# Level products of a gated recurrence: from two column halves of the array to four column quarters

## What was changed

Every level product and the diagonal are cut into stationaries of 32 tokens, so that each writes one quarter of the array's columns (a quarter of the PSUM partitions). Level 0 (64 keys with the 64 queries behind them) becomes two products that move 64 columns each. Level 1 was two products of 64x64, and becomes two of 32x32, the only quarters that its mask uses. Levels 2 to 6 and the diagonal were two of 64x64 each, and become four of 32x32 each. A unit has 28 products where it had 15. The masked copies and all waits stay.

```diff
-        HALF = P // 2
+        HALF, QUART = P // 2, P // 4
...
                     if l == 0:
-                        eng.matmul(out[0:HALF, at + HALF:at + P], KL[:, u % 2, 0, 0:HALF],
-                                   QR[:, u % 2, 0, HALF:P], start=True, stop=True, skip_group_check=True)
-                        continue
-                    for c in (0, HALF):
-                        eng.matmul(out[c:c + HALF, at + c:at + c + HALF], KL[:, u % 2, l, c:c + HALF],
-                                   QR[:, u % 2, l, c:c + HALF], start=True, stop=True, skip_group_check=True)
-                for c in (0, HALF):
-                    mm = eng.matmul(bank[3][c:c + HALF, 3 * P + c:3 * P + c + HALF],
-                                    kT[:, h, b * P + c:b * P + c + HALF],
-                                    projT[:, HQ + h, b * P + c:b * P + c + HALF], start=True, stop=True,
+                        tiles = [(k, HALF, HALF) for k in (0, QUART)]
+                    elif l == 1:
+                        tiles = [(k, k + QUART, QUART) for k in (0, HALF)]
+                    else:
+                        tiles = [(k, k, QUART) for k in range(0, P, QUART)]
+                    for k, q, w in tiles:
+                        eng.matmul(out[k:k + QUART, at + q:at + q + w], KL[:, u % 2, l, k:k + QUART],
+                                   QR[:, u % 2, l, q:q + w], start=True, stop=True, skip_group_check=True)
+                for k in range(0, P, QUART):
+                    mm = eng.matmul(bank[3][k:k + QUART, 3 * P + k:3 * P + k + QUART],
+                                    kT[:, h, b * P + k:b * P + k + QUART],
+                                    projT[:, HQ + h, b * P + k:b * P + k + QUART], start=True, stop=True,
                                     skip_group_check=True)
```

## The computation

```python
def step(state, xs):
    qb, kb, vb, bb = xs
    rel = bb[:, :, :, None, :] - bb[:, :, None, :, :]
    decay = jnp.exp(jnp.where(causal[:, :, None], rel, -jnp.inf))
    scores = jnp.einsum('bhtd,bhsd,bhtsd->bhts', qb, kb, decay)
    o_intra = jnp.einsum('bhts,bhsv->bhtv', scores, vb)
    o_inter = jnp.einsum('bhtd,bhdv->bhtv', qb * jnp.exp(bb), state)
    b_last = bb[:, :, -1:, :]
    k_dec = kb * jnp.exp(b_last - bb)
    new_state = state * jnp.exp(b_last[:, :, 0, :, None]) + jnp.einsum('bhsd,bhsv->bhdv', k_dec, vb)
    return new_state, o_intra + o_inter
```

## Where the time went without the edit

| what | value |
|---|---|
| time, median of 3 runs | 3594.2 us (3591.22 to 3595.65) |
| the profiled execution | 3594.43 us, its span 3592.7 us |
| TensorE matmul busy | 3440.7 us, 96% |
| VectorE busy | 1609.1 us, 45% |
| ScalarE busy | 1269.8 us, 35% |
| GpSimd busy | 1377.1 us, 38% |
| level products and diagonal (L1716, L1720, L1723) | 960 instructions, 10.8 + 33.8 + 11.2 us busy |

### Profiler output for the unedited kernel

One profiled execution on the slowest core, in us unless ns is written; L12 is line 12 of the kernel. 1 busy time (PEld: TensorE's weight loads), 2 busy tenths in 40 slices (PEclk: granted clock), 3 DMA queues, 4 the chain that ended last, 5 costly groups with the idle time before them and its releaser, 6 DMA issues. The chain is left out here.

```text
span 3592.7 us, 46022 instructions
## 1 busy us (share of the span) xinstructions
PE 3440.7 (96%) x16548; PEld 2714.9 (76%) x16548; DVE 1609.1 (45%) x2782; ACT 1269.8 (35%) x2154; POOL 1377.1 (38%) x599
## 2 busy tenths in 40 slices
PE   8999999899999999999999999999999899999998
PEld 6888766688878887766788877757888677568886
DVE  4441344644244433354644154764331447743312
ACT  3222346422232223255322244463222343642223
POOL 3444322244434443322344433304444433134444
PEclk9999999999999999999999999999999999999999
DMA  5333321133323333211233332102333321013332
GB/s 177 94 97 97 110 65 40 61 99 94 97 82 96 99 94 117 83 54 42 81 98 94 97 116 67 65 19 77 99 94 97 121 78 50 34 59 95 97 95 98
DMA packets 86335, 308.09 MB, mean 86 GB/s; under 512 B 11157, under 2 KB 11669, under 8 KB 84798
## 3 DMA queue, kind: packets, MB, share of 16 engines
q1 hardware_dynamic: 86206, 306.37, 27.0%
HBM read 301.59 MB, written 4.74 MB: 85 GB/s over the span
## 5 line engine op out<-in xcount | busy, mean ns | idle before, releaser
L329 POOL TENSOR_TENSOR wL<-ring,wH 128x1024 fp32r<-128x1024 f32 (+1 forms) x519 | 1267.5, 2442 | 2151.7 <-ACT wH L319 2055.3
L281 PE MATMUL bank<-hH,wH 128*128 128x512 f32 x2448 | 966.8, 395 | 11.0 <-DVE yT L756 4.8
L283 PE MATMUL bank<-hH,wL 128*128 128x512 f32 x2448 | 955.4, 390 | 0.0
L282 PE MATMUL bank<-hL,wH 128*128 128x512 f32 x2448 | 955.0, 390 | 0.0
L319 ACT ACTIVATE wH<-ring 128x1024 fp32r<-128x1024 f32 (+1 forms) x525 | 550.9, 1050 | 1127.8 <-PE bank L283 939.5
L281 PEld LDWEIGHTS bank<-hH,wH 128*128 128x128 f32 x2448 | 461.1, 188 | 115.7 <-issue 6.3
L283 PEld LDWEIGHTS bank<-hH,wL 128*128 128x128 f32 x2448 | 460.6, 188 | 97.4
L282 PEld LDWEIGHTS bank<-hL,wH 128*128 128x128 f32 x2448 | 461.2, 188 | 94.3 <-issue 1.4
L281 PE MATMUL bank<-guH,wH 128*128 128x512 f32 x1248 | 493.0, 395 | 2.3 <-ACT early L1152 1.4
L283 PE MATMUL bank<-guH,wL 128*128 128x512 f32 x1248 | 487.4, 391 | 0.0
L282 PE MATMUL bank<-guL,wH 128*128 128x512 f32 x1056 | 410.9, 389 | 0.0
(11 more groups left out here) (292 smaller groups left out, 3914.9 us busy)
## 6 DMA issues: line engine op xcount, KB each, us to landing
ring<-in_w SPq DMA_DIRECT2D x376, 512.0 KB, 3.5
ring<-in_down SPq DMA_DIRECT2D x96, 448.0 KB, 3.3
ring<-in_down SPq DMA_DIRECT2D x48, 512.0 KB, 3.5
ring<-in_next SPq DMA_DIRECT2D x16, 512.0 KB, 3.5
mix<-in_table SPq DMA_DIRECT2D x2, 2560.0 KB
mix<-spread SPq DMA_DIRECT2D x4, 768.0 KB, 6.4
mix<-row SPq DMA_DIRECT2D x1, 2560.0 KB
spread<-mix SPq DMA_DIRECT2D x1, 2560.0 KB, 7.6
```

What stands on the lines that cost most here:

```text
L281: eng.matmul(out, a, hi, start=first, stop=False)
L282: eng.matmul(out, a, lo, start=False, stop=False)
L283: return eng.matmul(out, b, hi, start=False, stop=last)
L329: eng.tensor_tensor(l[:, 0:width], ring[:, n % NSLOT, 0:width], h[:, 0:width], ALU.subtract).then_inc(w_lo, 1)
```

## A guess before measuring

TensorE was taken as the bound, with VectorE slack to spare: 0.36 us saved in each of 32 units, 11.5 us, less a little where another engine ends last, gives 10.5 us, so 3584 us, range 3576 to 3601.

## Timing with the edit

Run time stayed within half a per cent, down by 0.29%.

| what | before | after |
|---|---|---|
| time, median | 3593.66 us (13 runs) | 3581.68 us (13 runs) |
| ratio after to before | | 0.9971, 95% interval 0.9964 to 0.9978 |
| span of the profiled execution | 3592.7 us | 3578.1 us |
| one block of level products and diagonal | 1.08 us, 30 instructions | 0.73 us, 56 instructions |

What follows compares the result with a forecast made beforehand.

Steps and rivals of the forecast that it cites:

- What bounds the stage: Second block's recurrence: TensorE, busy 20.00 of 20.00 us, bounds the run; shortening its work shortens the run while VectorE keeps slack.
- The block's new length: Level products and diagonal of each unit: 56 instructions at 10 to 15 ns take 0.56 to 0.84 us, likely 0.72.
- the prediction's only term beside the pace: Start of each unit's new block: some 0.05 us added to the time of its 56 instructions.
- What the halves were bound by: Each unit's block: half the stationary and mostly half the moving columns, priced together at 10 to 15 ns an instruction.
- VectorE's slack: Recurrence of the second block: VectorE's idle time, 0.77 us a unit, is larger than the 0.36 us saved per unit.
- 1 us for units in which another engine ends last: Units where another engine ends last: a little taken off the 11.5 us saving, leaving 10.5 us.
- The first block: Block entered at a low granted clock, 1.90 us: its pace follows the array's clock and not the issue of instructions.
- The way to a slower kernel: Each unit's block: weight loads keep starts about 28 ns apart; block 1.6 us, time 3611 us; slower given 0.16.

## Looking back

### Why the prediction was right, and where it missed

The main cause of the measured gain is this: a unit's level products and diagonal now run in four column quarters side by side, with both their stationaries and their moving operands cut to 32 columns, so that 56 instructions take 0.73 us where 30 took 1.08. A block saves 0.34 us (1075 - 735 ns), 10.9 us in 32 blocks, and the stages that hold them became 10.45 us shorter, with a measured gain of 10.4 us (ratio 0.9971). With the same 56 instructions ordered quarter after quarter the block took 1.69 us and the kernel was slower than before, 1.0044 of its time. That shows that the smaller products pay only when quarters work side by side.

**What bounds the stage.** The prediction took TensorE as the bound, since it was busy 20.00 of 20.00 us, and so each us taken from it as a us of the kernel. That held for most units: 0.95 us added to each block by the order alone made the stages 29.7 us longer (32 blocks: 30.4), 0.57 us added by issuing the block twice made them 17.4 us longer (32 blocks: 18.2).

**The block's new length.** It was put at 0.56 to 0.84 us, likeliest 0.72, from eight instructions elsewhere in the kernel that used four quarters and started 12 ns apart, and from the first block, which took 1.90 us at a low clock. It measured 0.73 us. That it came so close to 0.72 is in part luck. The starts of the 56 instructions span 609 ns, a mean distance of 609 / 55 = 11 ns, which is inside the 10 to 15 ns. But it is a mean of three stretches that the prediction didn't see: some 0.15 us for the 8 instructions of levels 0 and 1, which use two quarters each, then 7.9 ns an instruction, then 11 ns in levels 5, 6 and the diagonal. Another 0.13 us pass from the last start to the next group (735 - 609 ns), where the prediction's only term beside the pace was 0.05 us. And the eight instructions that gave 12 ns moved 64 columns: they started at 0, 8, 15, 20, 80, 86, 94 and 100 ns, two fours with a wait between, so that 12 ns was no steady pace. When all products of the change moved 64 columns, instructions started 14 ns apart and the block took 1.01 us, outside the 0.56 to 0.84.

**What the halves were bound by.** The prediction named half the stationary columns and mostly half the moving ones together and gave them one price. The runs take them apart. With the 15 products of before moving 32 columns instead of 64, the block stayed at 1.05 us: the 64-column stationaries held the pace at 58 ns a pair. With the 28 products of the change moving 64 columns instead of 32, it took 1.01 us: the moved columns held it at 14 ns an instruction. Either half of the cut alone is worth 0.03 to 0.06 us of the 0.34. By these two runs the 64-column loads allowed a pair every 58 ns and the 64 moved columns one instruction of a quarter every 56 ns, so both had to shrink for a gain. And four quarters had to work side by side: in one quarter alone, instructions of the final size start 31.6 ns apart, 29 ns for the larger ones before.

**VectorE's slack.** This is the step that missed: VectorE's idle time, 0.77 us a unit, was taken as larger than the saving everywhere. It is a mean, and at the end of a layer there is less. The sums of the decays are made two units ahead, so none are left to do behind block 13 and block 14 (counted from 0 to 15). Before the change TensorE went from block 13 to block 14 in 4.48 us and from 14 to 15 in 4.69 us, and VectorE, with no idle stretch in its timeline, needed 4.50 us for such a round (from one unit's masked copies to the next, 2293.78 to 2298.28). So the slack there was practically nothing and 0.19 us. The distances fell by only 4.48 - 4.36 = 0.12 us and 4.69 - 4.51 = 0.18 us, where most rounds gained 0.34. Timelines of VectorE there, before and after (from one unit's copies to the next 4.50 and 4.51 us), and of TensorE after (the first matmul rows are the last of the projection products):

```profile
2293.78 0.48 DVE L1876 COPY_PREDICATED mix<-mix,bank 128x64 f32<-128x64 int32 x2
...
2298.28 0.49 DVE L1876 COPY_PREDICATED mix<-mix,bank 128x64 f32<-128x64 int32 x2
```
```profile
2284.33 0.48 DVE L1878 COPY_PREDICATED mix<-mix,bank 128x64 f32<-128x64 int32 x2
...
2284.98 1.75 DVE L1878 COPY_PREDICATED mix<-mix,bank 128x64 f32<-128x64 int32 x6
...
2288.84 0.48 DVE L1878 COPY_PREDICATED mix<-mix,bank 128x64 f32<-128x64 int32 x2
```
```profile
2286.12 0.39 PE L282 MATMUL bank<-hL,wH 128*128 128x512 f32 x1
2286.34 0.39 PE L283 MATMUL bank<-hH,wL 128*128 128x512 f32 x1
2286.88 0.34 PE L1722 MATMUL bank<-mix 128*32 128x64 f32 x8
```

TensorE's projection products start 0.23 us apart, so the block could have begun some 0.23 us behind the one at 2286.34, but for its usual 0.1 us of start. It began at 2286.88, 0.15 us behind the end of the masked copies of the unit before (2284.98 + 1.75 = 2286.73), for which the block waits by its semaphore. The prediction had taken off 1 us for units in which another engine ends last, without a row for it; the four such distances of both layers gave up about 4 times 0.2 = 0.8 us. That the two agree is luck.

**The first block.** The prediction read from the first block, 1.90 us at a low clock, that its pace follows the array's clock and not the issue of instructions. In the trace after it took 1.10 us, at the same granted clock of 0.50, half as long again as the 0.73 us at full clock; so it does follow the clock, though not in full. Of the 0.80 us that this first block became shorter, only 6.92 - 6.49 = 0.43 us reached the second block (2217.16 to 2224.08 before, 2212.22 to 2218.71 after).

**The way to a slower kernel.** It was that the pace of a short burst would fall back to 28 ns in a run of 56 instructions. With the block issued twice, 112 in a row, the second 56 took 10 ns each. The forecast gain was 10.5 us and the measured one 10.4. Its mechanism held, TensorE as the bound and four quarters at work together; that the numbers agree to 0.1 us is luck, as the pace had been put too slow (12 ns for 11) and what stands beside it too short (0.05 us for 0.13).

The Trainium skill, page "TensorEngine Tiling (Array Packing)", section "Instruction Overhead", puts some 60 cycles of overhead on each matmul, with one column as long as 60, and advises against tiling a dimension that is already small. The trace says where that ends: in one quarter, products of 32 columns start 31.6 ns apart, but instructions of four quarters 7.9 ns apart, 19 cycles at 2.4 GHz. The same page, section "Key Properties", says that different tiles load weights and multiply in parallel; the two orders of the same products, 0.73 and 1.69 us, agree.

### What to carry to other kernels

Where many small float32 products stand in a row on a busy TensorE, cut them into four column quarters, and order them so that neighbours fall into different tiles: here the order alone was worth 0.95 us a block, 0.73 against 1.69 us. Cut the stationary and the moving side together, since each of them held the pace alone when only the other was cut. Read a second engine's slack unit by unit and not as a mean, because the units with the least work of the first engine are those in which the second takes over.

### What the runs showed of the hardware that was not expected

- A pair of 64-column loads and products in two halves takes 58 ns whether 64 or 32 columns are moved. Four 32-column ones in four quarters take 56 ns with 64 columns moved and 31.6 ns with 32. One alone in its quarter takes 31.6 ns: four side by side cost no more than one.
- In the changed kernel the last 24 instructions of the block (levels 5, 6 and the diagonal) start 11 ns apart after 7.9 ns in the levels before, at the same offsets in the blocks looked at and again in the second pass of the doubled block, but not with 64 columns moved. It costs about 0.06 us a block (255 ns where 24 times 7.9 is 190). The quarters are no longer in step there: the first instruction of the diagonal starts at 2256.21, before the last two of level 6 (2256.22 and 2256.24). It isn't the length of the run; what it is stays open, and no run tried it.
